# Head pairs: one broadcast reciprocal of the two row sums, in place of a small reciprocal and a broadcasting copy

## The chip, the cores and the metric

The kernel runs on one core of a Trainium2 chip. The metric is the device time of one execution in microseconds (us); less is better. The kernel before takes 2902.53 us, the median of 3 runs that lie between 2900.31 and 2904.22 us.

## What is computed

Two networks follow one another on 1024 tokens of width 1024, in float32. The first is one layer with three mixers: gated linear attention, a sparse attention over the 256 best keys of each query (6 heads of width 64), and a pooling mixer. The second has two layers: a forgetting attention of 16 heads of width 64, then a dilated attention. The change touches the softmax attention of the sparse mixer and of the forgetting mixer. Cut to what matters, the second of them is

```python
s = jnp.einsum('bqhd,bkhd->bhqk', qi, k).astype(jnp.float32) * scale
s = s + ci[..., None] - ck[:, :, None, :]
s = jnp.where((kpos[None, :] <= pi[:, None])[None, None], s, -jnp.inf)
pr = jax.nn.softmax(s, axis=-1)
return jnp.einsum('bhqk,bkhd->bqhd', pr.astype(v.dtype), v)
...
return (o * jax.nn.silu(z)) @ w_out
```

The softmax divides by a row sum. The kernel takes exponentials that are not normalised, multiplies by the values, and multiplies the product by the reciprocal of the row sum afterwards.

## The kernel before, in words

The kernel is written engine by engine with its own semaphores; each engine runs its instructions in the order of the program text. Large products are made of three passes of a split operand (L904, L905, L906: high by high, high by low, low by high), and these fill most of TensorE's time. Weights are loaded by SyncE and split by GpSimd (L777, L779).

The part that the change touches is `pair_attention`, for kind `dsa` (the sparse mixer, 3 passes, about 465 to 620 us of the span) and kind `fox` (the forgetting mixer, 8 passes, about 788 to 1374 us). One pass handles two heads, which share the 128 partitions. Within a pass the queries go in 8 tiles of 128 rows, i = 0 to 7, and tile i has (i + 1) * 128 keys in chunks of at most 512. There are 11 passes and 88 tiles.

One tile takes this way through the engines:

- TensorE makes the scores of a chunk for both heads (`scores`, L1218).
- VectorE adds mask, decay or bias and takes the row extreme (`rows`: L2343 and L2364 for `fox`; L2352, L2355 and L2371 for `dsa`). The last of these gives `mx`, for which ScalarE's exponential waits. The second chunk's scores may be written once VectorE has read the first.
- ScalarE takes the exponential with a row sum (L1862; the sums lie in columns 16 and up of `st`), which gives `edone`.
- TensorE transposes the exponentials (L1232), ScalarE copies them out (L1872), TensorE multiplies by the values (`values`, L1247).
- VectorE turns the two row sums into reciprocals and spreads them over 2 x 64 columns of `o` (`reciprocals`, L2392 and L2394), which gives `rden`. TensorE transposes that tile (`spread`, L1255), so that the reciprocals stand along the columns, and VectorE multiplies gate, reciprocal and product together (`finish`, L2403, L2408, L2409, L2413; L2408 and L2413 in the last pass alone).

VectorE's order in round t of a pass is: the rows of tile t + 1 up to `mx`; the reciprocals of tile t; for `fox` the decays of the tile after (`near_decays`, L2386, two instructions); in round 0 the gate (L2432); `finish` of tile t - 1; then the rows of tile t + 2 in the next round. TensorE's order is: transposes of tile i, `spread` of tile i - 1, projection matmuls of a later pass, the second chunk's scores of tile i + 1, more projection, the values of tile i, the first scores of tile i + 2. In the last pass of `fox` there is no later pass to project, so this filling work is absent. In the last pass of `dsa` it is replaced by transposes of the residual (L1263), and in this pass and in the last of `fox` ScalarE and GpSimd also split rows of the mixer's output (L1804 and L784).

Of the kernel before, what the change touches and what calls it, by code (L numbers as in the profile page):

```python
# [16 lines left out]
P = 128  # L17
# [3 lines left out]
NT = T // P  # L21
# [287 lines left out]
def build(nc, a):  # L309
    ctx = ExitStack()  # L310
    with ctx:
# [75 lines left out]
        def wait_pass(eng, s, p, per, local):  # L387

            if p * per + local <= 0:
                return  # L390
            eng.wait_ge(s, p * per + local)
# [1747 lines left out]
        def _(dve):  # L2139
# [172 lines left out]
            def pair_attention(kind):  # L2312
                S, R, m = AT[kind], fields[kind], MIXER[kind]
                before, stores, ends = PAIRS_BEFORE[kind], STORES_BEFORE[kind], LAST_BEFORE[kind]
# [4 lines left out]
                def one(p, turn_, follow):  # L2319
# [68 lines left out]
                    def reciprocals(i):  # L2388

                        wait_pass(dve, S["edone"], before + p, 2 * NT, 2 * i + 2)  # L2390
                        inv = R["st"][:, 32 + 2 * i:34 + 2 * i]
                        dve.reciprocal(inv, R["st"][:, 16 + 2 * i:18 + 2 * i]).then_inc(S["inv"], 1)  # L2392
                        wait_pass(dve, S["inv"], before + p, NT, i + 1)
                        dve.tensor_copy(R["o"][:, i % 2].rearrange("p (h c) -> p h c", h=2),  # L2394
                                        inv.unsqueeze(2).broadcast_to([P, 2, 64])).then_inc(S["rden"], 1)

                    def finish(i, p=p, set_=set_of(kind, p), last=False):

# [25 lines left out]
                    for t in range(NT):  # L2424
                        if t + 1 < NT:
                            rows(t + 1, lambda: reciprocals(t))
                        else:
                            reciprocals(t)
                        if t == 0:

                            wait_pass(dve, S["gate"], before + p, 2, 1)
                            dve.scalar_tensor_tensor(Q["g"], R["e"], 1.0, Q["g"], ALU.add, ALU.mult).then_inc(S["gate"], 1)  # L2432
                            wait_pass(dve, S["gate"], before + p, 2, 2)
                        if t >= 1:
                            finish(t - 1, last=not follow)
# [329 lines left out]
```

## Time and profile before

| | us |
|---|---|
| median of 3 runs | 2902.53 |
| lowest, highest run | 2900.31, 2904.22 |
| the profiled execution | 2905.52 |
| span of the profiled execution | 2903.7 |
| TensorE busy | 2791.5 |
| VectorE busy | 1187.3 |
| ScalarE busy | 903.1 |
| GpSimd busy | 1023.4 |

The span runs from the first to the last instruction of the profiled execution; 1.8 us of that execution's own time lie around it. Its own time is 3.0 us above the median of the runs. Busy times are of the span, and each engine's own; they overlap.

### The profile page before, as it was taken

How to read it: one execution, taken by the hardware profiler on the slowest of the kernel's cores; microseconds unless marked ns; L12 is line 12 of the kernel's file. 1: busy time of each engine (PE TensorE's matmuls, PEld its weight loads, DVE VectorE, ACT ScalarE, POOL GpSimd, SP SyncE). 2: the span in 40 equal slices, each digit the busy share in tenths (PEclk: the TensorE clock that was granted, in tenths of full speed). 3: DMA queues.
4: the chain of work that ended last, by engine and by line, in shares of the span. 5: the costliest groups of instructions: out<-in, count | busy, mean ns of one | idle time of the engine just before them, and what ended most of it. 6: DMA issues, size and time to landing. Idle time of an engine off the chain costs nothing.

```text
span 2903.7 us, 41142 instructions
## 1 busy us (share of the span) xinstructions
PE 2791.5 (96%) x16908; PEld 2170.1 (75%) x16908; DVE 1187.3 (41%) x2813; ACT 903.1 (31%) x1701; POOL 1023.4 (35%) x447
## 2 busy tenths in 40 slices
PE   7999998899999999998999999999999999999998
PEld 5766675667777777775887778888888888887887
DVE  6979997556533333335345011111112121114423
ACT  5322413552333434334123222222222222214112
POOL 2542472133322222223541433333333323333542
PEclk8999998999999999999999999999999999999999
DMA  4110021131211111112221111111111111114211
GB/s 111 42 28 24 23 71 57 39 98 41 67 40 38 48 51 52 52 44 88 66 69 56 57 44 37 44 45 44 37 47 49 37 45 44 44 37 146 66 51 65
DMA packets 221334, 155.56 MB, mean 54 GB/s; under 512 B 25254, under 2 KB 207948, under 8 KB 221020
## 3 DMA queue, kind: packets, MB, share of 16 engines
q1 hardware_dynamic: 210076, 122.55, 14.6%
q10 hardware_dynamic: 11072, 30.39, 2.9%
q8 instruction: 134, 2.20, 0.3%
q14 instruction: 52, 0.43, 0.0%
HBM read 133.45 MB, written 19.47 MB: 53 GB/s over the span
## 4 chain that ended last, share of the span: by engine, by line
PE 51%; DVE 1%; issue 1%; ACT 1%; DMA 0%; ACTq 0%; DVEq 0%
PE proj L904 14%; PE proj L906 14%; PE proj L905 14%; PE out L1423 2%; PE score L1371 1%; PE score L1401 1%; PE score L1380 1%; PE proj L944 1%; PE out L906 0%; PE out L905 0%; PE out L904 0%; PE out L1390 0%; DMA y_scratch<-arena 0%; DVE arena L2343 0%; DVE arena L2470 0%
## 5 line engine op out<-in xcount | busy, mean ns | idle before, releaser
L904 PE MATMUL proj<-act_hi,w_hi 128*128 128x512 f32 x2560 | 1034.9, 404 | 10.4 <-ACT hT L1846 4.4
L906 PE MATMUL proj<-act_hi,w_lo 128*128 128x512 f32 x2560 | 1006.2, 393 | 0.0
L905 PE MATMUL proj<-act_lo,w_hi 128*128 128x512 f32 x2560 | 1005.7, 393 | 0.0
L777 POOL TENSOR_TENSOR w_hi<-w_raw,ones 128x1024 fp32r<-128x1024 f32 x175 | 420.6, 2403 | 1596.9 <-PE proj L906 1594.8
L904 PEld LDWEIGHTS proj<-act_hi,w_hi 128*128 128x128 f32 x2560 | 486.8, 190 | 123.6 <-issue 17.7
L906 PEld LDWEIGHTS proj<-act_hi,w_lo 128*128 128x128 f32 x2560 | 485.7, 190 | 105.4
L905 PEld LDWEIGHTS proj<-act_lo,w_hi 128*128 128x128 f32 x2560 | 487.2, 190 | 96.2 <-issue 0.2
L779 POOL TENSOR_TENSOR w_lo<-w_raw,w_hi 128x1024 fp32r<-128x1024 f32 x175 | 432.2, 2470 | 13.7
L1846 ACT ACTIVATE arena<-proj 128x512 f32<-128x512 f32 x236 | 175.9, 754 | 669.3 <-PE proj L906 645.3
L2470 DVE SCALAR_TENSOR_TENSOR arena<-arena,score 128x256 f32<-128x256 f32 (+1 forms) x192 | 76.1, 427 | 719.0 <-PE score L1371 677.3
L1872 ACT ACTIVATE arena<-score 128x512 f32<-128x512 f32 (+3 forms) x264 | 115.9, 487 | 199.6 <-PE score L1232 199.2
L2343 DVE CUSTOM_DVE_ANT_0 arena<-arena,score 128x512 f32<-128x512 f32 (+3 forms) x160 | 80.9, 543 | 217.3 <-PE score L1218 217.3
L2300 DVE MAX8 arena<-arena 128x8 f32<-128x640 f32 (+5 forms) x176 | 162.6, 924 | 5.3
L1862 ACT ACTIVATE arena<-arena 128x256 f32<-128x256 f32 (+7 forms) x176 | 135.1, 770 | 89.3 <-DVE arena L2364 55.5
L2302 DVE MATCH_REPLACE8 arena<-arena 128x640 f32<-128x640 f32 (+5 forms) x176 | 159.5, 906 | 0.0
L1232 PEld LDWEIGHTS score<-ident,arena 128*128 128x128 f32 x792 | 87.1, 142 | 82.0 <-issue 42.1
L1846 ACT ACTIVATE hT<-proj 128x512 f32<-128x512 f32 x78 | 66.2, 851 | 246.6 <-PE proj L906 237.9
L1232 PE MATMUL score<-ident,arena 128*128 128x128 f32 x792 | 120.3, 285 | 9.7 <-ACT arena L1862 9.0
L1218 PE MATMUL score<-arena 64*128 64x512 f32 (+3 forms) x432 | 101.3, 546 | 7.6 <-DVE arena L2343 4.4
L904 PE MATMUL proj<-res_parts,w_hi 128*128 128x512 f32 x256 | 99.8, 390 | 0.0
L906 PE MATMUL proj<-res_parts,w_lo 128*128 128x512 f32 x256 | 99.6, 389 | 0.0
L905 PE MATMUL proj<-res_parts,w_hi 128*128 128x512 f32 x256 | 99.6, 389 | 0.0
(268 smaller groups left out, 2879.7 us busy)
## 6 DMA issues: line engine op xcount, KB each, us to landing
w_raw<-dil_w_in_dram SPq DMA_DIRECT2D x80, 512.0 KB, 3.7
w_raw<-fox_w_in_dram SPq DMA_DIRECT2D x32, 512.0 KB, 4.1
w_raw<-w_in_dram SPq DMA_DIRECT2D x23, 512.0 KB, 3.7
y_scratch<-arena ACTq DMA_DIRECT2D x21, 512.0 KB, 3.5
act_lo<-y_scratch SPq DMA_DIRECT2D x21, 512.0 KB, 6.0
arena<-decay_scratch ACTq DMA_DIRECT2D x16, 512.0 KB, 5.7
w_raw<-ple_w_gate_dram SPq DMA_DIRECT2D x16, 512.0 KB, 3.7
arena<-x_dram SPq DMA_DIRECT2D x12, 512.0 KB, 4.8
```

The source lines that it names most:

```text
L777: pool.tensor_tensor(hi, raw, one.unsqueeze(1).broadcast_to([P, KB, P]), ALU.mult).then_inc(w_hi_done, 1)
L779: pool.tensor_tensor(lo, raw, hi.bitcast(F32), ALU.subtract).then_inc(w_split, 1)
L904: pe.matmul(bank, hi, a_hi, start=first, stop=False)
L905: pe.matmul(bank, hi, a_lo, start=False, stop=False)
L906: return pe.matmul(bank, lo, a_hi, start=False, stop=last)
L1218: mm = pe.matmul(score[:, 0, hh * 512:hh * 512 + w], Q["q"][0][rows, i * P:(i + 1) * P], Q["k"][0][rows, lo:lo + w], start=True, stop=True)
L1232: mm = pe.transpose(score[:, 1, hh * 512 + b * P:hh * 512 + (b + 1) * P], R["p"][hh][i % 2][:, (b0 + b) * P:(b0 + b + 1) * P], ident[:, :])
L1846: act.activation(dst, src, ACT.Copy, scale=scale if role == "q" else 1.0).then_inc(pass_free[half], 1)
L1862: act.activation(R["p"][hh][i % 2][:, 0:width], R["p"][hh][i % 2][:, 0:width], ACT.Exp, bias=R["st"][:, s:s + 1], scale=-1.0, accum_out=R[ ...
L1872: act.activation(R["pT"][hh][:, q % 2, 0:nb * P], score[:, 1, hh * 512:hh * 512 + nb * P], ACT.Copy).then_inc(S["te"], 1)
L2300: dve.max(top8, scores[:, 0:w]).then_inc(IX["top"], 1)
L2302: dve.match_replace(row, top8, row, -3e38).then_inc(IX["top"], 1)
```

## The change

In `reciprocals(i)` the reciprocal of the two row sums no longer goes to a place of its own (columns 32 and up of `st`), from which a copy spreads it. One reciprocal reads the two sums with a stride of zero over 64 columns each and writes all 128 columns of `o`. The semaphore `inv` between the two instructions is no longer used. A wait for `y` of tile i - 2 is added ahead of the reciprocal: that tile's `finish` read the same buffer of `o`. Lines behind the change move up by two.

```diff
                         wait_pass(dve, S["edone"], before + p, 2 * NT, 2 * i + 2)
-                        inv = R["st"][:, 32 + 2 * i:34 + 2 * i]
-                        dve.reciprocal(inv, R["st"][:, 16 + 2 * i:18 + 2 * i]).then_inc(S["inv"], 1)
-                        wait_pass(dve, S["inv"], before + p, NT, i + 1)
-                        dve.tensor_copy(R["o"][:, i % 2].rearrange("p (h c) -> p h c", h=2),
-                                        inv.unsqueeze(2).broadcast_to([P, 2, 64])).then_inc(S["rden"], 1)
+                        wait_pass(dve, S["y"], before + p, NT, i - 1)
+                        dve.reciprocal(R["o"][:, i % 2].rearrange("p (h c) -> p h c", h=2),
+                                       R["st"][:, 16 + 2 * i:18 + 2 * i].unsqueeze(2).broadcast_to([P, 2, 64])).then_inc(S["rden"], 1)
```

On VectorE one round of the first `dsa` pass reads as follows, before (-) and after (+), from the row extreme of tile 3 over the reciprocals of tile 2 and `finish` of tile 1 to the rows of the next tile; the names in square brackets are semaphores.

```order
 L2371 ISA arena 128x1
-L2392 RECIPROCAL arena<-arena 128x2 [waits pair_edone]
-L2394 COPY arena<-arena 128x128 [waits pair_inv]
-L2403 SCALAR_TENSOR_TENSOR arena<-out,hT 128x128 [waits pair_bc]
-L2409 TENSOR_TENSOR arena<-out,arena 128x128 [waits pair_mix]
+L2392 RECIPROCAL arena<-arena 128x128 [waits pair_y,pair_edone]
+L2401 SCALAR_TENSOR_TENSOR arena<-out,hT 128x128 [waits pair_bc]
+L2407 TENSOR_TENSOR arena<-out,arena 128x128 [waits pair_mix]
```

Nothing changes place: two instructions have become one, of 128 columns, and the other engines have the same instructions in the same order (the two multiplications differ only by their line numbers).

## Rows read from the trace of the kernel before

**Rows 1.** The page, busy time, share of the span, instructions:

```profile
PE 2791.5 (96%) x16908; PEld 2170.1 (75%) x16908; DVE 1187.3 (41%) x2813; ACT 903.1 (31%) x1701; POOL 1023.4 (35%) x447
```

**Rows 2.** Busy time by stretch: stretch, length, engines' busy time, granted clock, DMA share, GB/s:

```profile
470.00:475.00 5.00, 4.77 (x15) 3.57 (x16) 2.53 (x13) 1.36 (x5) 0.00 (x0) 0.66 0.00 0
...
935.00:1010.00 75.00, 74.16 (x470) 54.76 (x469) 29.01 (x121) 29.75 (x67) 19.04 (x8) 1.00 0.18 50
...
1300.00:1375.00 75.00, 64.31 (x449) 44.53 (x448) 40.77 (x156) 37.17 (x76) 21.22 (x9) 0.91 0.22 71
```

**Rows 3.** VectorE's groups by form: shapes, count | busy us, mean ns | idle before:

```profile
L2394 DVE COPY arena<-arena 128x128 f32<-128x128 f32 x88 | 28.8, 328 | 3.0
...
L2392 DVE RECIPROCAL arena<-arena 128x2 f32<-128x2 f32 x88 | 14.1, 160 | 12.8 <-ACT arena L1862 12.8
...
L2487 DVE RECIPROCAL arena<-arena 128x1 f32<-128x1 f32 x64 | 9.8, 153 | 0.0
...
L2568 DVE RECIPROCAL small<-small 128x4 f32<-128x4 f32 x2 | 0.4, 180 | 3.4 <-ACT small L2011 3.4
...
L2234 DVE RECIPROCAL hT<-hT 128x32 f32<-128x32 f32 x1 | 0.3, 342 | 0.0
```

**Rows 4.** VectorE in time, third `fox` pass: start us, duration us [idle before]:

```profile
947.63 0.42 DVE L2343 CUSTOM_DVE_ANT_0 arena<-arena,score 128x256 f32<-128x256 f32 x1 [0.60 <-PE score L1218]
...
982.97 0.69 DVE L2343 CUSTOM_DVE_ANT_0 arena<-arena,score 128x512 f32<-128x512 f32 x1 [2.88 <-PE score L1218]
```

**Rows 5.** VectorE in time, last `fox` pass, round 4:

```profile
1345.51 0.16 DVE L2392 RECIPROCAL arena<-arena 128x2 f32<-128x2 f32 x1
1345.71 0.23 DVE L2394 COPY arena<-arena 128x128 f32<-128x128 f32 x1
1345.85 0.48 DVE L2386 TENSOR_TENSOR arena<-arena,diag 128x128 f32<-128x128 f32 x2
...
1347.37 0.68 DVE L2343 CUSTOM_DVE_ANT_0 arena<-arena,score 128x512 f32<-128x512 f32 x1
```

**Rows 6.** TensorE in time, last `fox` pass, rounds 4 and 5:

```profile
1348.73 0.92 PE L1218 MATMUL score<-arena 64*128 64x384 f32 x4 [0.60 <-DVE arena L2343]
...
1354.48 1.13 PE L1218 MATMUL score<-arena 64*128 64x512 f32 x4 [0.39 <-DVE arena L2343]
```

**Rows 7.** VectorE in time, `dsa` passes:

```profile
497.22 0.16 DVE L2392 RECIPROCAL arena<-arena 128x2 f32<-128x2 f32 x1
...
498.69 0.68 DVE L2352 CUSTOM_DVE_ANT_0 arena<-arena,score 128x512 f32<-128x512 bf16 x1
...
511.74 0.68 DVE L2352 CUSTOM_DVE_ANT_0 arena<-arena,score 128x512 f32<-128x512 bf16 x1
...
593.65 0.29 DVE L2413 TENSOR_TENSOR act_lo<-arena,act_hi 128x128 fp32r<-128x128 f32 x1
...
595.00 0.29 DVE L2355 TENSOR_TENSOR arena<-score,arena 128x128 f32<-128x128 f32 x1
```

**Rows 8.** TensorE in time, `dsa` passes:

```profile
470.23 0.70 PE L1218 MATMUL score<-hT 64*128 64x256 f32 x4 [1.95 <-DVE arena L2355]
...
499.43 0.70 PE L1218 MATMUL score<-hT 64*128 64x256 f32 x4
...
512.68 1.13 PE L1218 MATMUL score<-hT 64*128 64x512 f32 x4
...
595.35 0.49 PE L1218 MATMUL score<-arena 64*128 64x128 f32 x4
...
600.70 0.70 PE L1218 MATMUL score<-arena 64*128 64x256 f32 x4
```

**Rows 9.** VectorE in time, last `fox` pass, round 2:

```profile
1331.66 1.87 DVE L2394 COPY arena<-arena 128x128 f32<-128x128 f32 x1
```

**Rows 10.** GpSimd in time, last `dsa` pass and last `fox` pass:

```profile
594.66 2.36 POOL L784 TENSOR_TENSOR act_lo<-act_lo,act_hi 128x1024 fp32r<-128x1024 f32 x1 [2.87 <-ACT act_hi L1804]
...
1328.76 4.69 POOL L784 TENSOR_TENSOR act_lo<-act_lo,act_hi 128x1024 fp32r<-128x1024 f32 x2 [8.87 <-ACT act_hi L1804]
```

## The prediction

> **What bounds the kernel now.** I read the page's busy times first. TensorE is busy for 96% of the span and VectorE for 41% [rows 1], so a change to VectorE matters only where TensorE waits for it. The stretches say where that is. In a `fox` pass that has a later pass to project, TensorE is busy for 74.16 of 75 us; in the stretch with the last one, which has none, for 64.31 of 75 us while VectorE works 40.77 us in place of 29.01 [rows 2]. The timelines of VectorE and TensorE then show each round, and what I look for in them is one thing: what the instruction behind the reciprocals waited for. Where VectorE waited for TensorE's scores, the wait is slack, and a longer reciprocal eats it. Where VectorE runs on without idle time and TensorE's next scores wait for VectorE, a longer reciprocal is paid in full.
>
> **The price of the wide reciprocal.** It is not in the trace, and everything hangs on it. Now the stretch from the reciprocal to the next instruction takes 1345.85 - 1345.51 = 0.34 us, semaphore and copy with it; the next instruction starts 0.09 us before the copy has ended (1345.71 + 0.23 - 1345.85) [rows 5]. The reciprocals of the trace take 153, 160, 180 and 342 ns for 1, 2, 4 and 32 columns [rows 3]. From 4 to 32 columns that is 162 / 28 = 5.8 ns a column, from 1 to 4 it is 27 / 3 = 9.0 ns. For 128 columns the first slope gives 342 + 96 x 5.8 = 0.90 us, the second 153 + 127 x 9.0 = 1.30 us. At the very least it takes what the copy of the same shape takes undisturbed, 0.23 us. I take 0.92 us, near the 32-column row, as that is the nearest form and the small ones are mostly fixed cost. The range of shapes behind it is thin: one instruction. With 0.09 us overlapped, the new stretch is 0.83 us, so a round is **0.49 us longer** on VectorE. The other values give -0.20 and +0.87 us.
>
> [...]
>
> Over 88 rounds VectorE works 88 x 0.49 = 43 us more. The share that lies on the path is read round by round.
>
> **The seven `fox` passes with projection: 0.** There VectorE waits 0.60 us for scores in round 0 and 2.88 us or more in the later rounds (982.97 stands for these) [rows 4]. TensorE's own queue sets that moment. `spread` of tile i comes a whole round later than the reciprocal. If this cover were gone (a reciprocal over 1 us), round 0 would be the first to show.
>
> **The last `fox` pass: +1.0 us.** In round 4 VectorE runs from the reciprocal at 1345.51 to the scores' instruction at 1347.37 without idle time [rows 5], and TensorE's next scores, at 1348.73, wait 0.60 us for it [rows 6]. Round 5 is the same, with 0.39 us of TensorE's waiting at 1354.48 [rows 6]. These two pay 0.49 us each. In rounds 0, 1, 3, 6 and 7 VectorE stands idle before the round is out, for about as long or longer, which covers it. Round 2 is special: the copy took 1.87 us in place of 0.23, and ended at 1333.53, just when GpSimd's work (1328.76 + 4.69 = 1333.45) did [rows 9, 10]. A copy within SBUF waits for GpSimd there; the two-column reciprocal ahead of it did not. The next instruction, L2386, is of a kind that also waits in such places, and so inherits that stall. I book 0.
>
> **The `dsa` passes: +1.9 us.** In round 3 of the first pass VectorE goes without idle time from the reciprocal (497.22) to the end of the first chunk, 498.69 + 0.68 = 499.37, and TensorE's next scores start at 499.43 [rows 7, 8]. The read of the first chunk releases them. That pays 0.45 us. In round 5 the read ends at 511.74 + 0.68 = 512.42 and the scores start at 512.68, about 0.26 us later [rows 7, 8]: 0.2 us. The second pass repeats the first. In the last pass round 2 is tight (595.00 + 0.29 = 595.29, scores at 595.35) and pays 0.45; round 3 has about 0.35 us of slack (scores at 600.70) and pays 0.15 [rows 7, 8]. That makes 2 x 0.65 + 0.6 = 1.9 us.
>
> **Edits at no cost.** The added wait for `y` of tile i - 2 asks for something that VectorE itself finished a round before; nothing queues behind it that would not anyway. The dropped wait for `inv` and the dropped copy are in the 0.34 us already. `rden` comes up to 0.5 us later, and every `spread` comes later than that. Behind 1375 us nothing of the change remains; TensorE is the bound there and carries the delay on.
>
> **The sum:** 1.0 + 1.9 = +2.9 us on the profiled execution's 2905.5 us, 2908.4 us. That execution lies 3.0 us over the median of the runs, so for the median I say 2902.5 + 2.9 = **2905.4 us**. A measurement of this kernel can tell about 0.2%, 5.8 us, from no change.
>
> **Rivals.**
> 1. *The wide reciprocal is dearer*, 8 to 9 ns a column. For it: the rows of 1 to 4 columns. Against it: the row of 32. At +0.87 us a round the tight rounds pay about 0.85 each (two in `fox`, three in `dsa`), the three with slack (two rounds 5 of `dsa`, one round 3) 0.6, 0.6 and 0.5, and one further round of the last `dsa` pass 0.3: 4.3 + 1.7 + 0.3 = +6.3 us, so 2908.8 us. [...] Chance 20%.
> 2. *A collision with GpSimd*, the mechanism that makes it slower. In round 2 of the last `dsa` pass the subtraction L2413 runs at 593.65 for 0.29 us, and GpSimd's starts at 594.66 [rows 7, 10]. From 0.72 us of delay on the two overlap, and VectorE may stand for GpSimd's 2.36 us. That adds about 2.3 us to rival 1: +8.6 us, 2911.1 us. It needs a reciprocal over 1.15 us. Chance 7%.
> 3. *TensorE's clock falls once or twice more.* [...] If it falls: 2.9 + 1.7 = +4.6 us, twice +6.3 us: 2907.1 or 2908.8 us. Chance 10%.
> 4. *The reciprocal costs no more than another instruction of its width*, the change does for VectorE what it seems to. Each round is 0.20 us shorter, and the five tight ones give back at most 1.0 us: 2901.5 us. The 32-column row speaks against it. Chance 5%.
> 5. *The copies' stalls were worth something*: 88 x (328 - 227) ns = 8.9 us of VectorE's time over the shortest copies' [rows 3, 5]. The late ones lie in rounds with slack or before an instruction that inherits them, so half of it reaching the end, -4.5 us plus 2.9, is already generous; for over 0.2% nearly all must. Chance 3%.
>
> **How the numbers follow.** My forecast has 55%, the rivals 45% together. Slower by over 0.2%: half of rival 1, rival 2 and the double case of rival 3, 20%. Faster by over 0.2%: 3%. Within 0.2%: 77%. The range leaves out rival 2 and the far end of rival 5 and takes in the run's own scatter: 2901.5 to 2910.0 us.
>
> **What would show it.** The wide reciprocal's mean duration should be 0.9 us, x88, VectorE busy some 43 us longer. In the last `fox` pass rounds 4 and 5 should show TensorE idle for 0.5 us more, the middle `fox` passes TensorE as busy as before, VectorE's waits for scores 0.5 us shorter. The prediction is wrong if the reciprocal takes 0.3 us or over 1.2 us, if TensorE waits at `spread` (L1255), or if the middle passes grow.

## Result and profile after

| | before | after |
|---|---|---|
| median of 11 runs, us | 2902.97 | 2910.09 |
| lowest, highest | 2900.31, 2904.22 | 2900.80, 2916.12 |
| the profiled execution | 2905.52 | 2908.63 |

The ratio is 1.0026, with a 95% interval of 1.0017 to 1.0036: **slower by about 7 us**, where 2.9 was forecast. The median lies 0.09 us outside the forecast range and 4.7 us above the forecast. The two profiled executions are only 3.1 us apart. The profile of the kernel before is an execution 2.5 us above its median, that of the changed kernel one 1.5 us below; the stages below show where they differ.

The page, busy time of the changed kernel (with [rows 1]):

```profile
PE 2792.4 (96%) x16908; PEld 2170.2 (75%) x16908; DVE 1227.4 (42%) x2725; ACT 903.3 (31%) x1701; POOL 1023.5 (35%) x447
```

VectorE works 40.1 us more in 88 fewer instructions, and TensorE as much as before. The wide reciprocal, by form and then by line (instructions, shortest/median/longest in ns, first and last start):

```profile
L2392 DVE RECIPROCAL arena<-arena 128x128 f32<-128x128 f32 x88 | 83.5, 949 | 7.6 <-ACT arena L1862 7.5
...
L2392 DVE RECIPROCAL arena<-arena x88: 941/949/954, 471.9 to 1365.3; 128x128 f32<-128x128 f32 x88
```

It takes 949 ns, where 920 was forecast. The stretches of [rows 2], and one that was not looked at ahead of the prediction, the stage between the `dsa` and the `fox` passes:

```profile
470.00:475.00 5.00, 5.00 (x18) 3.73 (x15) 2.54 (x9) 1.32 (x5) 0.00 (x0) 0.66 0.00 0
935.00:1010.00 75.00, 74.17 (x462) 54.61 (x460) 31.66 (x114) 29.32 (x67) 19.04 (x8) 1.00 0.18 50
1300.00:1375.00 75.00, 62.80 (x459) 44.19 (x458) 44.67 (x148) 40.28 (x83) 26.01 (x11) 0.95 0.22 71
615.00:790.00 175.00, 163.60 (x759) 131.32 (x758) 95.34 (x132) 53.06 (x86) 59.48 (x26) 0.95 0.15 40
```

The same last stretch of the kernel before:

```profile
615.00:790.00 175.00, 162.72 (x779) 130.24 (x777) 94.92 (x137) 55.85 (x93) 62.21 (x27) 0.99 0.15 41
```

A middle `fox` pass keeps TensorE busy for 74.17 of 75 us while VectorE works 2.65 us more in it. What changed is the granted clock between 615 and 790 us: 0.95 in place of 0.99. No instruction of the change lies there after 621 us.

**Stage by stage.** The stages are cut at VectorE's reciprocals of `pair_attention`: the start of a pass's first one to that of the next pass, and "between" from the last one of `dsa` to the first of `fox`. For "between" these are, in the kernel before:

```profile
618.68 0.17 DVE L2392 RECIPROCAL arena<-arena 128x2 f32<-128x2 f32 x1 [0.57 <-ACT arena L1862]
...
792.93 0.16 DVE L2392 RECIPROCAL arena<-arena 128x2 f32<-128x2 f32 x1
```

and after:

```profile
619.41 0.95 DVE L2392 RECIPROCAL arena<-arena 128x128 f32<-128x128 f32 x1
...
799.50 0.95 DVE L2392 RECIPROCAL arena<-arena 128x128 f32<-128x128 f32 x1
```

| | before, us | after | difference | forecast |
|---|---|---|---|---|
| `dsa` passes 0, 1, 2 | 56.62, 51.20, 38.38 | 57.15, 51.47, 38.91 | +1.33 | +1.9 |
| between | 174.26 | 180.08 | **+5.8** | 0 |
| `fox` passes 0 to 6 | 528.93 | 529.06 | +0.1 | 0 |
| last `fox` pass | 37.89 | 36.72 | -1.2 | +1.0 |
| up to the first, behind the last | 2016.42 | 2013.44 | -3.0 | 0 |

The last two rows hold clock falls that differ between executions of one kernel: in the profile of the changed kernel the stretch 1300 to 1375 was granted 0.95 and the last `fox` pass took 36.72 us, in that of its repeat 0.91, and the pass took 38.18 us. The stage between is the finding: 5.8 us lie in a stage that the change does not touch.

**What happens in that stage.** TensorE stands once for 4.4 us, for the layer norm's split on VectorE. Before:

```profile
715.79 0.40 PE L984 MATMUL proj<-act_hi,w_lo 128*128 128x512 f32 x1
720.60 0.80 PE L987 MATMUL proj<-act_lo,w_hi 128*128 128x512 f32 x1 [4.41 <-DVE act_lo L2598]
```

After:

```profile
716.52 0.40 PE L984 MATMUL proj<-act_hi,w_lo 128*128 128x512 f32 x1
721.31 0.80 PE L987 MATMUL proj<-act_lo,w_hi 128*128 128x512 f32 x1 [4.40 <-DVE act_lo L2596]
```

The wait is the same. What the clock does behind it is not. Stretches, before:

```profile
720.00:725.00 5.00, 4.40 (x19) 3.46 (x19) 4.59 (x7) 1.86 (x3) 0.00 (x0) 0.66 0.41 101
725.00:730.00 5.00, 5.00 (x26) 4.21 (x27) 3.81 (x10) 2.35 (x5) 0.00 (x0) 1.00 0.00 0
730.00:735.00 5.00, 5.00 (x28) 4.07 (x26) 2.04 (x4) 1.11 (x2) 0.00 (x0) 1.00 0.00 0
```

After:

```profile
715.00:720.00 5.00, 1.92 (x7) 0.81 (x6) 4.03 (x6) 2.97 (x6) 2.94 (x2) 0.96 0.00 0
720.00:725.00 5.00, 3.69 (x10) 2.68 (x10) 4.69 (x8) 1.89 (x3) 0.00 (x0) 0.50 0.42 105
725.00:730.00 5.00, 5.00 (x20) 4.61 (x20) 2.17 (x7) 1.43 (x4) 0.00 (x0) 0.50 0.00 0
730.00:735.00 5.00, 5.00 (x16) 3.92 (x16) 2.42 (x6) 0.91 (x2) 0.00 (x0) 0.67 0.01 3
```

A granted clock of 0.50 is the lower level here: of the first 2850 stretches of 1 us neither profile has one below it, and 2717 in the kernel before and 2707 in the changed one are at 1.00. The kernel before spent 5 x 0.34 x 2 = 3.4 us there, none of it ahead of 720 us. After, it is 5 x 0.04 x 2 + 5 + 5 + 5 x 0.33 x 2 = 13.7 us, 10.3 us more. Sixteen products of one column show what the level means: in the kernel before they come just after the clock has risen again (723 to 724 us was granted 0.67, 724 to 725 us 1.00), in the changed one while it is low (0.50), and take nearly twice as long. TensorE in time, before and then after:

```profile
723.81 1.84 PE L957 MATMUL out<-ones,arena 128*128 128x1 f32 x16
```

```profile
724.64 3.41 PE L957 MATMUL out<-ones,arena 128*128 128x1 f32 x16
```

The changed kernel also has a second fall in this stage, which the kernel before has not. The stretch around it, before and then after:

```profile
765.00:775.00 10.00, 9.17 (x44) 7.42 (x43) 1.19 (x4) 1.68 (x3) 2.30 (x2) 1.00 0.40 112
```

```profile
765.00:775.00 10.00, 8.53 (x31) 6.91 (x32) 6.09 (x11) 1.69 (x3) 4.90 (x2) 0.83 0.54 166
```

That is 10 x 0.17 x 2 = 3.4 us more, so the stage has 17.1 us at the lower level in place of 3.4. As an estimate, 13.7 us at half the clock lose 6.8 us if TensorE has work all the time; the stage grew by 5.8.

### The profile page after: what moved, and what is told of

It reads as the page before. It is cut to its first block, busy times and chain, and to the rows that moved or that the text cites. A ratio compares the mean times of both kernels' runs of the same rounds, so it can differ in the third digit from the quotient of the medians.

```text
span 2906.8 us, 41140 instructions
## 1 busy us (share of the span) xinstructions
PE 2792.4 (96%) x16908; PEld 2170.2 (75%) x16908; DVE 1227.4 (42%) x2725; ACT 903.3 (31%) x1701; POOL 1023.5 (35%) x447
## 4 chain that ended last, share of the span: by engine, by line
PE 50%; DVE 2%; issue 1%; ACT 1%; DMA 0%; ACTq 0%; DVEq 0%
PE proj L904 14%; PE proj L906 14%; PE proj L905 14%; PE out L1423 2%; PE score L1371 1%; PE score L1401 1%; PE score L1380 1%; PE proj L944 1%; PE out L906 0%; PE out L905 0%; PE out L904 0%; PE out L1390 0%; DMA y_scratch<-arena 0%; DVE arena L2343 0%; DVE arena L2468 0%
## 5 line engine op out<-in xcount | busy, mean ns | idle before, releaser
L779 POOL TENSOR_TENSOR w_lo<-w_raw,w_hi 128x1024 fp32r<-128x1024 f32 x175 | 432.3, 2470 | 13.7
L1846 ACT ACTIVATE hT<-proj 128x512 f32<-128x512 f32 x78 | 66.3, 851 | 246.4 <-PE proj L906 237.8
```

What stands on the lines that cost most here:

```text
L779: pool.tensor_tensor(lo, raw, hi.bitcast(F32), ALU.subtract).then_inc(w_split, 1)
L1846: act.activation(dst, src, ACT.Copy, scale=scale if role == "q" else 1.0).then_inc(pass_free[half], 1)
```

## Experiments

The theories. **A**: the tight rounds cost about 3 us, the rest is TensorE's clock between the `dsa` and the `fox` passes, which depends on the moment at which TensorE comes there. **B**: the wide reciprocal itself costs it, through VectorE's time anywhere. **C**: the added wait for `y` does.

The 18 runs in one table: "passes" is what the three `dsa` passes gained over before in the profiled execution, "between" the length of the stage between. The ratio is against the kernel before on the same chip. Where nothing is added in brackets, 11 runs stand behind it. Each profile gives one execution's stage lengths.

```
run          passes  between  median    ratio [95%]
before         -     174.26   2901.5 to 2902.7 (15 to 33 runs a job)
again        +1.34   180.03   2908.26   1.0022 [1.0013, 1.0030]
y_wait_only  -0.01   177.41   2904.86   1.0006 [0.9998, 1.0015]
wide_middle  -0.02   174.23   2902.22   1.0001 [0.9992, 1.0010]
wide_eight   +2.19   175.38   2908.76   1.0021 [1.0011, 1.0030]
wide_dsa     +1.35   180.09   2907.45   1.0019 [1.0010, 1.0028]
wide_fox     -0.09   174.24   2903.34   1.0007 [0.9998, 1.0016]
late_before  +2.63   178.36   2909.66   1.0026 [1.0016, 1.0035] (9)
late_after   +5.32   175.37   2909.22   1.0027 [1.0017, 1.0037] (8)
late_after5  +1.90   177.24   2908.64   1.0030 [1.0019, 1.0041] (7)
scalar_copy  +0.56   180.51   2909.16   1.0028 [1.0016, 1.0039] (6)
no_copy      +6.67   174.29   2931.87   1.0106 [1.0091, 1.0121] (4)
twice       +15.70   179.22   2936.57   1.0128 [1.0111, 1.0144] (4)
hold_0_6     +0.60   173.65   2900.60   1.0002 [0.9993, 1.0011]
hold_1_4     +1.35   172.82   2900.99   1.0000 [0.9991, 1.0009]
hold_2_4     +2.33   171.87   2903.16   1.0004 [0.9995, 1.0013]
hold_3_4     +3.56   170.89   2902.50   1.0004 [0.9995, 1.0013]
entry_0_6    +0.55   180.37   2907.24   1.0018 [1.0009, 1.0028]
entry_1_4    +1.48   183.15   2911.50   1.0034 [1.0022, 1.0047] (5)
```

**1. The change again: `again`.** No edit.

> The changed kernel once more, for a second profile. Theory A (the tight rounds pay about 0.47 us each, 2.9 us in all, and the rest of the 7 us is time at TensorE's lower clock, which differs from execution to execution): +5 to +9 us, runs scattered over some 10 us, and the granted clock lower in the slower runs. Theory B (the added VectorE time costs the full 7 us through its own waits, the same in every execution): +7 us, and in the profile every place behind the attention passes is 7 us later than before at an equal clock.

2908.26 us, 5.9 above the kernel before on the same chip, and the stage between is 180.03 us again: it repeats to 0.05 us in another execution.

**2. The wait alone: `y_wait_only`.**

```diff
+                        wait_pass(dve, S["y"], before + p, NT, i - 1)
                         inv = R["st"][:, 32 + 2 * i:34 + 2 * i]
```

> The kernel before with the added wait for y alone; reciprocal and copy as before. Both theories: no change, within 1 us, and a scatter of some 4 us as before. If the wait itself cost something (theory C), part of the 7 us shows here.

+1.7 us by the ratio, with an interval that holds zero. The passes are unchanged to 0.01 us, so the wait stops nobody and C falls as a mechanism. But this profile has 177.41 us between. The stage can move by 3 us with no edit that delays the passes (the section after this one comes back to it).

**3. Where the wide form is: `wide_middle`, `wide_fox`, `wide_dsa`, `wide_eight`.** All four choose the form by a condition: `fox` passes 0 to 6 (56 rounds), all of `fox` (64), all of `dsa` (24), and the eight rounds that the prediction called tight or nearly so. The edit of `wide_middle`, cut (the count for `inv` in the other rounds is left out):

```diff
+                        if kind == "fox" and p < 7:
+                            wait_pass(dve, S["y"], before + p, NT, i - 1)
+                            dve.reciprocal(R["o"][:, i % 2].rearrange("p (h c) -> p h c", h=2),
+                                           R["st"][:, 16 + 2 * i:18 + 2 * i].unsqueeze(2).broadcast_to([P, 2, 64])).then_inc(S["rden"], 1)
+                            return
```

> The wide reciprocal in the seven fox passes with projection alone (56 of 88 rounds), small reciprocal and copy in the rest. Theory A: no change, within 1.5 us, since TensorE never waits there and its clock is at its upper level throughout. Theory B, if the cost goes with the added VectorE time (27 of 43 us): about +4.5 us.

> The wide reciprocal in the eight rounds alone that the prediction let pay (rounds 3 and 5 of the first two dsa passes, 2 and 3 of the last one, 4 and 5 of the last fox pass). Theory A: +2.9 us on VectorE's chain, and some of the clock's part, so +3 to +7 us. If the clock's part comes from idle time in other rounds, +3 only. Theory B by VectorE time (4 us of 43): +0.6 us.

> The wide reciprocal in the 24 dsa rounds alone. Theory A2: +1.9 us as predicted for these (1.3 to 1.9), plus the loss in the stage behind, in all +4 to +6 us, nearly the whole of the changed kernel's. Theory B by rounds: 24 of the 32 rounds outside the middle passes, +5 us, but in the stages themselves and not in the one behind them.

> The wide reciprocal in all 64 fox rounds, small reciprocal and copy in the 24 dsa rounds. Theory A2: the stage between dsa and fox is reached as before and takes 174.2 us; only the last fox pass pays, +1.0 us, so +0.5 to +2 us in all. Theory B (the loss comes with the wide reciprocal wherever it is): 64 of 88 rounds, +5 us.

56 wide reciprocals in the middle passes cost nothing (1.0001). B falls: VectorE's added 27 us there are covered. All of `fox` adds 2 us with an interval that holds zero. Its last pass is 0.87 us longer (38.76 to 37.89) at nearly the same clock in the two profiles (0.84 and 0.83): the forecast's +1.0. The 24 rounds of `dsa` carry the loss: 1.0019, with passes and stage between just as in the changed kernel. The eight rounds also give it (1.0021), though this profile shows +1.39 inside the third pass and only +1.12 between. It is the fastest of that kernel's 11 executions (2902.83 us, median 2908.76), so its stages are not those of the typical one.

**4. Delay in a `dsa` pass: `late_before`, `late_after`, `late_after5`.** Small reciprocals are chained ahead of the one of pass 1, round 3 (seven in the kernel before; ten in the changed one) or round 5 (five in the changed one).

```diff
+                        if (kind, p, i) == ("dsa", 1, 3):
+                            for _ in range(7):
+                                dve.reciprocal(R["st"][:, 46:48], R["st"][:, 16 + 2 * i:18 + 2 * i]).then_inc(late, 1)
+                                n_late[0] += 1
+                                dve.wait_ge(late, n_late[0])
```

> The kernel before, with seven extra two-column reciprocals one behind the other (about 1.4 us) in round 3 of the second dsa pass and nothing else. Theory A2 (what costs the other 3 to 4 us is that the stage between the dsa and the fox passes is reached 1.3 us later against TensorE's clock, and then loses more at the lower level): the stage from the last dsa reciprocal to the first fox one grows from 174.3 us to about 180, with more low clock, and the whole kernel is +1.4 +4 = +5 us or so, as slow as the changed one, without one wide reciprocal. Theory B2 (the wide reciprocals themselves bring the loss): +1.4 us, stage as before.

> The changed kernel, with ten extra two-column reciprocals (about 1.95 us) in round 3 of the second dsa pass. Theory A2: the stage after the dsa passes is reached at a moment at which it is short again, 174 us in place of 180, so the kernel gets faster by about 6 - 2 = 4 us although work was added: +3 to +4 us against before in place of +6 to +7. Theory B2: slower by the 2 us, +8 to +9 us against before.

> The changed kernel with five extra two-column reciprocals (about 0.95 us) in round 5 of the second dsa pass. Theory A2: the stage behind the dsa passes is reached as late as in the run wide_eight and takes about 175.4 us in place of 180.1; if the extra delay costs no clock of its own in its pass, the kernel is 3 to 4 us faster than the changed one although it does more: +2 to +4 us against before. Theory B2: 1 us slower than the changed one, +7 to +8 us.

The two with delay in the changed kernel were expected to win back 3 to 4 us by a later arrival, and did not. The stage between did become shorter (175.37 and 177.24 in place of 180.08). In `late_after` the delay brought a clock fall of its own in pass 1 (0.69 granted from 549 to 560 us): ten links of 0.2 us made that pass 4.7 us longer than before. In `late_after5` pass 1 has no such fall (1.00 from 540 to 585 us), and the stages in its profile don't add up to its 1.0030: where that loss lies is not shown. The kernel before became as slow as the changed one by 1.4 us of delay in one round (1.0026), with a clock fall in pass 1 (0.72 from 549 to 555 us) and 4.1 us more between.

**5. Other ways to spread: `scalar_copy`, `no_copy`.** In the first, the spreading copy of the kernel before goes to ScalarE, behind the exponentials of tile i + 1. In the second there is no copy; TensorE spreads, by two products with the two columns as a stride-0 operand. The edit of `scalar_copy`, cut to what matters:

```diff
-                        wait_pass(dve, S["inv"], before + p, NT, i + 1)
-                        dve.tensor_copy(R["o"][:, i % 2].rearrange("p (h c) -> p h c", h=2),
-                                        inv.unsqueeze(2).broadcast_to([P, 2, 64])).then_inc(S["rden"], 1)
+                        wait_pass(act, S["inv"], before + p, NT, i + 1)
+                        wait_pass(act, S["y"], before + p, NT, i - 1)
+                        act.activation(R["o"][:, i % 2].rearrange("p (h c) -> p h c", h=2),
+                                       R["st"][:, 32 + 2 * i:34 + 2 * i].unsqueeze(2).broadcast_to([P, 2, 64]),
+                                       ACT.Copy).then_inc(S["rden"], 1)
```

And for `no_copy`, against the changed kernel, cut (VectorE's reciprocal is the two-column one again):

```diff
-                        pe.transpose(obanks[i % 2][:, 256:384], R["o"][:, i % 2], ident[:, :]).then_inc(S["bc"], 1)
+                        for hh in range(2):
+                            mm = pe.matmul(obanks[i % 2][64 * hh:64 * hh + 64, 256:384],
+                                           R["st"][:, 32 + 2 * i + hh:33 + 2 * i + hh].broadcast_to([P, 64]), ident[:, :],
+                                           start=True, stop=True)
+                        mm.then_inc(S["bc"], 1)
```

> The other half of the idea: VectorE makes the two-column reciprocal, ScalarE spreads it over 128 columns behind its exponentials (88 more ScalarE instructions of some 0.35 us). A round of VectorE is about 0.17 us shorter than before, ScalarE has idle time in nearly every round. Theory A2: about -1 us from the eight tight rounds, the stage behind the dsa passes reached 0.4 to 0.6 us earlier, so it may take anything from 174 to 180 us; the time lies between -2 and +4 us against before.

> The other way to drop the copy: VectorE makes only the two-column reciprocal, and TensorE reads each of its columns with a stride of zero as the stationary operand of a product with the identity, two 64-column products in place of one 128-column transpose. A round of VectorE is 0.17 to 0.2 us shorter, TensorE has 88 more small products (0.06 to 0.13 us each, 5 to 11 us in all, in passes that TensorE bounds). If TensorE's added time counts: +3 to +9 us; if the tight rounds' gain and no more counts: -1 us. By theory A2 the earlier arrival at the stage behind the dsa passes can shift it by some us either way.

`scalar_copy` relieves VectorE, has no wide reciprocal, leaves the passes of `fox` as they were (528.94 and 37.67 us) and arrives 0.56 us late at the stage between. That stage is 180.51 us, and the kernel is as slow as the changed one (1.0028). So the loss is not the wide reciprocal's own. `no_copy` is slower by 30 us for another reason. Its spreading products keep TensorE busy for 39.3 us, where the 88 transposes took 25.2. The kernel before, then this one, with two records for each of its 176 products:

```profile
L1255 PE MATMUL out<-ident,arena 128*128 128x128 f32 x88 | 25.2, 286 | 0.0
```

```profile
L1256 PE MATMUL out<-ident,arena 128*64 128x128 f32 x352 | 39.3, 302 | 0.0
```

The seven middle `fox` passes are 23.74 us longer, 0.42 us for each of the 56 rounds, where TensorE is the bound. The products' own 14 us over all 88 rounds are part of that; where the rest goes is not shown. The expectation, +3 to +9 us, missed it.

**6. Twice the suspected cost: `twice`.** The wide reciprocal runs twice in each round, one behind the other. The edit, cut to its added lines:

```diff
+                                       R["st"][:, 16 + 2 * i:18 + 2 * i].unsqueeze(2).broadcast_to([P, 2, 64])).then_inc(S["inv"], 1)
+                        wait_pass(dve, S["inv"], before + p, NT, i + 1)
+                        dve.reciprocal(R["o"][:, i % 2].rearrange("p (h c) -> p h c", h=2),
```

> The changed kernel with its wide reciprocal done twice, one behind the other: a round of VectorE is 0.89 us longer still, 1.35 us over before. By the slack of each round: the first dsa pass +2.3 us against before (1.33 in round 3, about 1.0 in round 5), the middle fox passes still within 0.5 us, the last fox pass +3 us or more. In all +8 to +10 us from the tight rounds, plus or minus 5 us of clock. Theory B (the cost goes with VectorE's added time, 43 us giving 7): 119 us more give +19 us.

The median is 35 us above before, where 8 to 10 plus or minus 5 were expected. The middle `fox` passes do not notice even this: 528.92 us, with VectorE working 40.81 of 75 us in place of 29.01. The passes without a later projection pay: the last of `dsa` +11.4, the last of `fox` +11.9 us. VectorE in time, last `dsa` pass:

```profile
607.62 0.29 DVE L2409 TENSOR_TENSOR act_hi<-out,arena 128x128 fp32r<-128x128 f32 x1
607.83 0.28 DVE L2410 TENSOR_TENSOR arena<-out,arena 128x128 f32<-128x128 f32 x1
608.21 2.27 DVE L2414 TENSOR_TENSOR act_lo<-arena,act_hi 128x128 fp32r<-128x128 f32 x1
...
616.82 2.47 DVE L2414 TENSOR_TENSOR act_lo<-arena,act_hi 128x128 fp32r<-128x128 f32 x1
```

GpSimd in time, the same stretch:

```profile
607.97 2.37 POOL L784 TENSOR_TENSOR act_lo<-act_lo,act_hi 128x1024 fp32r<-128x1024 f32 x1 [5.90 <-ACT act_hi L1804]
616.80 2.35 POOL L784 TENSOR_TENSOR act_lo<-act_lo,act_hi 128x1024 fp32r<-128x1024 f32 x1 [6.46 <-ACT act_hi L1804]
```

The subtraction ends when GpSimd's instruction does (607.97 + 2.37 = 610.34 against 608.21 + 2.27 = 610.48). In the last `dsa` pass four of these subtractions take 2.02 to 2.47 us in place of 0.29, 7.7 us more together, and in the last `fox` pass five take 1.58 to 2.42, 8.5 us more. This is rival 2 of the prediction, in its place and at about its price for each collision, and the expectation left it out. These two passes also have 9.3 and 10.0 us more at the lower clock than in the kernel before (0.91 and 0.77 granted, in place of 1.00 and 0.83), so the stalls are not the whole of it.

**7. The arrival by itself: `hold_0_6` to `hold_3_4`, then `entry_0_6` and `entry_1_4`.** All are the kernel before with 3, 7, 12 or 17 chained small reciprocals. The first four have them ahead of the last reciprocal of `dsa` (the edit of 4 with `("dsa", 2, 7)`).

> The kernel before, with three small reciprocals chained ahead of the last one of the three dsa passes, whose spread TensorE asks for at once: about 0.6 us of delay at the entry of the stage between the dsa and the fox passes, and nothing else. If the moment of arrival alone decides what the wait inside that stage costs, the profile shows that stage about 180 us long in place of 174.3 (the late copy of the run before arrived 0.56 us later and had 180.5), and the time is some 3 to 6 us above before. If the stage does not depend on the moment of arrival, it stays at 174.3 and the time is 0.6 us above before.

> The same with seven such reciprocals, about 1.4 us of delay, as much as the whole change brings there. By the moment of arrival: the stage is 180 us long as in the changed kernel, with 17 us at the low clock, though no wide reciprocal is in the kernel, and the time is that of the changed kernel, 5 to 7 us above before. By the other: 174.3, and 1.4 us above.

> The same with twelve, about 2.4 us. By the moment of arrival: the stage is some 175.4 us long (as in the two kernels that arrived 2.2 us later), so that more delay costs less: 3.5 us above before. By the other: 2.4 us above.

> The same with seventeen, about 3.4 us. By the moment of arrival the stage is back at 174.3 us, so the whole costs its own 3.4 us, no more. By a theory in which any later arrival costs clock, the stage stays at 180 and the time is over 9 us above before. In all four the dsa passes ahead and the fox passes behind are expected unchanged.

These missed their aim. The later the cut between the stages, the shorter the stage behind it (174.26 - 171.87 = 2.39 for 2.4 us put in), and the times are those of before (1.0000 to 1.0004). TensorE has projections to do ahead of the last `spread`, and 3.4 us are covered. As a test of a dependence on the arrival they say nothing; as a control they show that delay which TensorE does not feel costs nothing.

The last two have the delay where TensorE does feel it: ahead of the last tile's row extreme, for which its exponential waits.

```diff
                             wait_pass(dve, S["sread"], before + p, C, starts[i + 1])
+                            if (p, i) == (2, 7):
+                                for _ in range(3):
+                                    dve.reciprocal(R["st"][:, 46:48], R["st"][:, 16:18]).then_inc(late, 1)
+                                    n_late[0] += 1
+                                    dve.wait_ge(late, n_late[0])
```

> The delays of the four runs before were hidden: TensorE started its projections at the same moment as before, and asks for the last spread later. Here three small reciprocals are chained in the kernel before ahead of the row extreme of the last tile (pass 2, tile 7), for which the exponential waits, for which TensorE's last transposes wait (0.48 us in the profile of before): 0.6 us that TensorE gets in full. By the moment of arrival the stage behind the dsa passes is 180.5 us long, as after the late copy of ScalarE, in place of 174.3, and the time is 4 to 6.5 us above before. If the stage does not care, it is 174.3 and the time 0.6 us above.

> The same with seven, 1.4 us. By the moment of arrival the stage is 180.0 us long with 17 us at the low clock, as in the changed kernel and its repeat, and the time is that of the changed kernel, 5 to 7 us above before, with no wide reciprocal in the kernel. If the stage does not care, 174.3 and 1.4 us above. The dsa passes 0 and 1 and the seven middle fox passes are expected unchanged by either.

`entry_0_6` is the clean case. The passes gain 0.55 us, and the stage between gains 6.1. The ends of that stage:

```profile
618.60 0.17 DVE L2400 RECIPROCAL arena<-arena 128x2 f32<-128x2 f32 x1 [0.57 <-ACT arena L1863]
...
798.97 0.16 DVE L2400 RECIPROCAL arena<-arena 128x2 f32<-128x2 f32 x1
```

TensorE has the same wait at the layer norm, and the stretches behind it are those of the changed kernel:

```profile
720.47 0.79 PE L988 MATMUL proj<-act_lo,w_hi 128*128 128x512 f32 x1 [4.43 <-DVE act_lo L2606]
```

```profile
720.00:725.00 5.00, 4.53 (x14) 3.52 (x14) 4.46 (x7) 1.74 (x3) 0.00 (x0) 0.50 0.38 97
725.00:730.00 5.00, 5.00 (x18) 4.42 (x18) 2.29 (x6) 1.71 (x4) 0.00 (x0) 0.50 0.00 0
730.00:735.00 5.00, 5.00 (x16) 3.94 (x16) 1.68 (x5) 0.63 (x1) 0.00 (x0) 0.67 0.01 3
```

The ratio, 1.0018 [1.0009, 1.0028], is 5.2 us for 0.55 us of delay, and its interval overlaps that of the changed kernel; the medians are 4.6 us apart. `entry_1_4` was expected at 180.0 us between and has 183.15. TensorE's new wait of 1.51 us at its last transposes is followed by a further clock fall at about 624 us (0.57 from there to 628 us), which the expectation did not reckon with. Its ratio is 1.0034.

A profile is one execution, but the record has the mean granted clock of every execution, and these say the same. Over all executions of a kernel, with the kernel before on the same chip behind the stroke, the mean is 0.9777 / 0.9792 for `again`, 0.9775 / 0.9802 for `wide_dsa`, 0.9777 / 0.9803 for `scalar_copy` and 0.9785 / 0.9799 for `entry_0_6`. It is 0.9796 / 0.9803 for `wide_fox`, and 0.9798 to 0.9803 / 0.9802 for the four `hold` kernels. As an estimate from these, 0.0014 to 0.0027 of 2905 us are 4 to 8 us of TensorE's time lost in the four slow ones, and at most 2 in the others. The kernel before itself lies between 0.9792 and 0.9803 on the five chips, so the single values are good to some 3 us.

## Why the prediction was wrong

The direction and the tight rounds were right, the size was not, and one step failed.

- **The price of the wide reciprocal: right.** Forecast 0.92, measured 0.949 us. Over the one-column row of [rows 3] that is (949 - 153) / 127 = 6.3 ns a column. The slope from the 32-column row was the right one. Rival 1's 8 to 9 ns a column were not, and it falls: the rows of 1 to 4 columns give 9.0 ns, and no run shows 8. Round 4 of the last `fox` pass, from the reciprocal to the next scores' instruction, is 1352.43 - 1350.11 = 2.32 us, where [rows 5] give 1347.37 - 1345.51 = 1.86: +0.46, forecast 0.49. VectorE in time, round 4, after:

```profile
1350.11 0.95 DVE L2392 RECIPROCAL arena<-arena 128x128 f32<-128x128 f32 x1
1350.97 0.42 DVE L2386 TENSOR_TENSOR arena<-arena,diag 128x128 f32<-128x128 f32 x2
...
1352.43 0.68 DVE L2343 CUSTOM_DVE_ANT_0 arena<-arena,score 128x512 f32<-128x512 f32 x1
```

- **The middle `fox` passes: right.** +0.13 us for 56 rounds, and 1.0001 with the wide form there alone.
- **The last `fox` pass: right.** TensorE's waits of [rows 6] grew from 0.60 and 0.39 to 1.07 and 0.85 us, so by 0.47 and 0.46; the pass by 0.87 us in `wide_fox`, forecast 1.0. After, TensorE in time:

```profile
1353.79 0.92 PE L1218 MATMUL score<-arena 64*128 64x384 f32 x4 [1.07 <-DVE arena L2343]
...
1360.01 1.13 PE L1218 MATMUL score<-arena 64*128 64x512 f32 x4 [0.85 <-DVE arena L2343]
```

- **The `dsa` passes: right place, somewhat too dear.** +1.33 us in place of +1.9. Passes 0 and 2 paid 0.53 each, pass 1 only 0.27; "the second pass repeats the first" was taken for granted and not read. The 0.53 of pass 2 includes a clock fall that the forecast did not have, shown below.
- **The wait for `y`: right**, nothing waits for it (the passes of `y_wait_only` are the same to 0.01 us).
- **The copies' stalls: right.** The 8.9 us of stalls are gone with the copies, and no stage became shorter by it. In the middle passes the next instruction inherits the stall (0.69 us, shown in the last section), as the text said of L2386 for round 2.
- **The failed step is rival 3, and the sum that left it out.** Rival 3 prices a fall at 1.7 us, with a chance of 10%. That is the loss that the stretch 470 to 475 us of [rows 2] shows, 5 x (1 - 0.66), and it came with a wait of 1.95 us [rows 8]; the *new* idle times lengthen waits of 0.60 and 0.39 us [rows 6]. The text did not ask what a later arrival does to an *old* wait. The 4.4 us wait at the layer norm is in both kernels. The stage around it is 174.3 or 180.1 us long, so the price of the event is 5.8 us, over three times the 1.7. `entry_0_6` shows that a delay of 0.55 us is enough for it, without anything else of the change. The sum "TensorE carries the delay on" holds for the 1.33 and 0.87 us. It is false that nothing is added on the way. With this term the sum is 1.33 + 0.87 + 5.8 = 8.0 us, and measured were 7.1 (the changed kernel) and 5.9 (its repeat).

Rival 3 itself also came true once. The changed kernel, its repeat, `wide_dsa` and `wide_eight` have a fall at the turn to the last `dsa` pass that the kernel before has not (0.69, 0.66, 0.68 and 0.66 in a stretch of 5 us there). The stretch before, and then after:

```profile
580.00:585.00 5.00, 4.30 (x35) 2.69 (x34) 4.19 (x19) 4.69 (x14) 0.00 (x0) 1.00 1.01 342
```

```profile
580.00:585.00 5.00, 5.00 (x31) 3.18 (x31) 3.97 (x13) 4.07 (x13) 0.00 (x0) 0.69 0.95 330
```

It cost little: TensorE did without 0.70 us of waiting in this stretch, and the whole pass is 0.53 us longer. `entry_0_6` has no such fall (1.00 from 575 to 585 us) and still has the long stage, so this one is not its cause.

**What stays open: which moment of arrival brings which length.** In order of the delay in the passes, the stage was 180.4 (0.55), 180.5 (0.56), 180.1 (1.33), 183.2 (1.48), 177.2 (1.90), 175.4 (2.19), 178.4 (2.63), 175.4 (5.32), 174.3 (6.67) and 179.2 us (15.70). And `y_wait_only` had 177.4 with no delay, so the delay alone does not fix it.

The traces order the near cases better. Take the time from the clock's fall at the start of the first `dsa` pass to the start of the layer norm's wait. The stretches in which that fall lies, in the kernel before, `y_wait_only`, `entry_0_6` and the changed kernel:

```profile
471.00:472.00 1.00, 1.00 (x3) 0.80 (x4) 0.97 (x3) 0.90 (x4) 0.00 (x0) 0.53 0.00 0
```

```profile
467.00:468.00 1.00, 1.00 (x4) 0.81 (x3) 0.83 (x3) 1.00 (x5) 0.00 (x0) 0.54 0.00 0
```

```profile
470.00:471.00 1.00, 1.00 (x6) 0.66 (x3) 0.74 (x4) 1.00 (x5) 0.00 (x0) 0.71 0.00 0
```

```profile
470.00:471.00 1.00, 1.00 (x6) 0.62 (x3) 0.74 (x4) 1.00 (x5) 0.00 (x0) 0.74 0.00 0
```

The fall of the kernel before is at 472 - 2 x 0.47 = 471.06 us, and its wait starts at 715.79 + 0.40 = 716.19: 245.13 us. In the same way it is 245.24 us in `y_wait_only`, 245.6 in `entry_0_6` and 246.4 in the changed kernel. In the seven profiles at 244.98 to 245.14 us (the kernel before, `wide_middle`, `wide_fox`, the four `hold` kernels) the stage has 3.4 us at the lower level. At 245.24 it has about 10, and in the five from 245.6 to 246.5 (these two, `again`, `wide_dsa`, `scalar_copy`) 17.1. So `y_wait_only` fits: TensorE came 0.1 us later by this measure, though nothing in the edit delays it. The kernels with longer delays have further clock falls ahead of the wait (`entry_1_4` at about 624 and 716 us, `late_before` at about 550 and 710 us) and follow no single order. This is read from one execution of each kernel; no run set that moment in steps of 0.1 us.

Why the clock stays low for so long is open too. TensorE counts as busy for 5.00 of 5 us from 725 to 730 us in the changed kernel, but up to 728.05 us that is with the sixteen one-column products. Whether they have to do with it no run shows.

And the stages of a profile don't add up to the median everywhere: `wide_eight` has 3.3 us in the passes and between, and 6.1 by its ratio. The clock falls before and behind these stages vary, as the 0.91, 0.95 and 0.91 from 1300 to 1375 us in the kernel before, the changed one and its repeat show.

## What to carry to other kernels

This kernel, bound by TensorE, lost more from a short delay than the delay. Look for the longest waits of TensorE *behind* the edit, unchanged ones too, and read the granted clock there. If the clock falls at one of them, put the stage's possible lengths into the range, for any edit that shifts its start by a fraction of a microsecond. To tell such a loss from the edit's own, shift the start with nothing else changed, at a place where TensorE really waits (the four `hold` runs show how easily it does not).

And here a broadcast input did not make a division cheaper: the wide reciprocal was paid by output column, 0.95 us for 128 columns, of which 126 repeat a result. A small reciprocal and a copy take 0.16 + 0.23 us.

## What the runs showed of the hardware

- **The same wait, two prices.** From TensorE's wait of 4.4 us on, the granted clock was at 0.50 for 3.4 us in one kernel and for 13.7 us in the other, and both lengths of the stage came back in other kernels (174.23 to 174.29 us in four profiles, 180.03 to 180.51 in five). The stage's 5.8 us are 0.2% of the span, and most of this change's loss. What sets the moment at which the clock rises again no run shows.
- **The wide reciprocal does not wait for GpSimd, the copy does.** In the third `fox` pass the copy of round 2 took 1.29 us in place of 0.23, beside GpSimd's split. VectorE in time, before:

```profile
957.33 1.29 DVE L2394 COPY arena<-arena 128x128 f32<-128x128 f32 x1
```

At the same place after, GpSimd and then VectorE in time:

```profile
962.72 2.41 POOL L779 TENSOR_TENSOR w_lo<-w_raw,w_hi 128x1024 fp32r<-128x1024 f32 x1
```

```profile
963.73 0.95 DVE L2392 RECIPROCAL arena<-arena 128x128 f32<-128x128 f32 x1
964.59 0.69 DVE L2386 TENSOR_TENSOR arena<-arena,diag 128x128 f32<-128x128 f32 x1
```

The reciprocal runs at its usual 0.95 us in the middle of GpSimd's instruction, and the two-input addition behind it waits until that ends (962.72 + 2.41 = 965.13). All 88 lie between 941 and 954 ns, while the copies reached 1867. So the copy and the addition with its two inputs in `arena` and `diag` waited for GpSimd, and the reciprocal with its one input did not. Why they differ no run shows.
